# Prompt attention of a hybrid decoder step: where the first head pair's weights are fetched, and a loop over head pairs written out

## The chip, the cores and the metric

One core of a Trainium2 chip runs the whole program: TensorE (PE) multiplies, VectorE (DVE), ScalarE (ACT) and GpSimd (POOL) do the elementwise work, SyncE (SP) issues most of the transfers. The metric is the device time of one execution in microseconds; the median of three runs counts.

## The reference

One inference step of a two-layer trunk. Layer 0 is multi-head latent attention, layer 1 a gated recurrence; each has its own input and output projection. What matters here is layer 0 for the prompt (1,024 tokens; 64 sample tokens travel along in the same tiles):

```python
u = h @ w_in                                            # first_projection
q_a, kv_a, k_pe, z = split(u, [512, 768, 832])
q = (rmsnorm(q_a, g_q) @ w_qb).reshape(B, T, 8, 192)    # 8 heads, 128 + 64 columns each
q_nope, q_pe = q[..., :128], q[..., 128:]
q_lat = einsum('bthn,chn->bthc', q_nope, w_uk)
ckv, kpe = rmsnorm(kv_a, g_kv), rope(k_pe, pos)
s = (q_lat . ckv + rope(q_pe) . kpe) * SM_SCALE         # causal over the prompt
p = softmax(s)
out = (((p @ ckv) @ w_uv) * silu(z)) @ w_o
```

All data are float32.

## The kernel before

The program runs in parts, each a block of five instruction streams (one per engine) that are synchronised by counted semaphores. Between two parts all engines meet at a barrier, and the semaphores are cleared (`part_over`, L1950 to L1953). The order of the work on each engine is the order in which it is written; nothing is planned at run time.

**Layer 0's projection** (`first_projection`, L290 to L642) computes 15 feature blocks of 128 columns of `w_in` on PE. Each is 96 matmuls, since weights and inputs are split into a high and a low part and three products are added (`split_matmul`, L77 to L81). Python loops write this stream out in full. ACT evacuates a block (L396) and splits the weights (L390), DVE makes the low part (L456), SP loads the weights two blocks ahead (`load`, L334). Between the blocks lie small tasks; the normalisation of `q_a` and of the latent `ckv` ends with DVE L481, which counts the semaphore `normed` to 6. The scratch tiles of these tasks (`s0`, `s2`, `s3`) lie in `arena`.

**Prompt attention** (`prompt_attention`, L666 to L978) takes the heads in four pairs. The weights of one pair are four pieces of `w_qb` (`w_q`) and one piece each of `w_uk` and `w_uv`; they lie in `arena`, in a single buffer, where the projection had its scratch tiles. SP loads pair 0 first (`load(0)`, L727), and each later pair as soon as PE has finished with the weights of the one before it (L729). For each pair PE

- transposes `w_uk` (L893), which ACT copies (L759);
- projects the pair's queries and keys (L885, through `project`) and values (L908), with ACT and DVE splitting the results into high and low parts (L764, L774, L812);
- runs 16 steps of scores (L79 to L81, L928, L929, L932), transposes of the probabilities (L943) and products with the values (L956), with DVE and ACT doing the softmax (L840 to L850, L782, L793) and DVE the gate (L857);
- at the end waits for the last of each (L976 to L978).

The four pairs are a loop of the machine on PE, ACT and DVE, with a counter in a register; SP loops over pairs 1 to 3. Before its loop PE waits for the rope keys' high and low parts (`kpe_hh`, `kpe_ll`), made by ACT L755 and DVE L808, which the scores read. In the loop it waits for the weights (`wkv_in`, `wq_in`).

Of the kernel before, what the change touches and what calls it, by code (L numbers as in the profile page):

```python
# [22 lines left out]
ds = bass.ds  # L23

P = 128
# [4 lines left out]
T = NP + NS  # L30
TQ = T // 4
NT = 9
H, NOPE, ROPE, VD = 8, 128, 64, 128
QL, KVL = 512, 256
QC, VC = QL // P, KVL // P
HQ = NOPE + ROPE
# [250 lines left out]
                turn_mod(NF - 1).then_inc(modt_done, 1)  # L287


def first_projection(nc, bank, io, k, u_T, a, arena, c_T, w, outs):  # L290


# [4 lines left out]
    with ExitStack() as ctx:  # L297
        sb = lambda n, shape, dt=F32: ctx.enter_context(nc.sbuf_tensor(n, shape, dt))
        sem = k["semaphore"]
# [8 lines left out]
        part = lambda at, n: arena[:, at:at + n]  # L308
# [14 lines left out]
        table_in, sq_done, sum_done, ms_done, std_done = (sem(n) for n in ("table_in", "lat_sq", "lat_sum", "lat_ms", "lat_std"))  # L323
        normed, own_d, rope_d, kpe_done = (sem(n) for n in ("lat_normed", "lat_own", "lat_rope", "kpe_done"))
        pages_in, pages_d, pages_p = sem("pages_in"), sem("pages_d"), sem("pages_p")
        rows_turned, rows_kept = sem("rows_turned"), sem("rows_kept")
        rows_stored = [sem(f"rows_stored{b}") for b in range(NBUF)]
        region = lambda r: bank[:, 4 * r:4 * r + 4, :]
        n_rows = lambda t: P if t < NT - 1 else NS
# [1 line left out]
        with nc.Block() as block:  # L331
            @block.sync
            def _(sp):
                def load(i):  # L334
                    if i >= 4:
                        sp.wait_ge(w_hi_done, i - 3)
                        sp.wait_ge(w_lo_done, i - 3)
                    sp.dma_start(w_raw[:, i % 2, :, :], in0_weights(io, i)).then_inc(w_in[i % 2], 16)

                def load_ada(n):  # L340
                    if n:
                        sp.wait_ge(ada_ps, n)
                    col = 512 * (ADA[n] % 6)
                    sp.dma_start(w_ada, io["w_ada"][ADA[n] // 6].rearrange("(k p) f -> p k f", p=P)[:, :, col:col + 512]).then_inc(ada_in, 16)

                def store(t):
                    n, b = n_rows(t), t % NBUF
                    sp.wait_ge(rows_kept, t + 1)
                    ckv = outs[2][0, 0] if t < NT - 1 else outs[4][0].rearrange("b t c -> (b t) c")
                    pe_ = outs[3][0, 0] if t < NT - 1 else outs[5][0].rearrange("b t c -> (b t) c")  # L350
                    at = slice(P * t, P * t + P) if t < NT - 1 else slice(0, NS)
                    sp.dma_start(ckv[at, :], rows_out[0:n, b, 0:KVL]).then_inc(rows_stored[b], 16)
                    sp.dma_start(pe_[at, :], rows_out[0:n, b, KVL:]).then_inc(rows_stored[b], 16)

                load(2)
                load(3)
                load_ada(0)
                for layer in range(2):
                    sp.dma_start(gate_b[:, layer, :], io["b_ada"][layer:layer + 1, 2 * D:3 * D].broadcast_to([1 + NB, D])
                                 ).then_inc(gate_b_in, 16)  # L360
                sp.wait_ge(lo_done, KC)
                sp.dma_start(a["cos"], io["cos"]).then_inc(table_in, 16)
                sp.dma_start(a["sin"], io["sin"]).then_inc(table_in, 16)
                sp.dma_start(page_rows, io["page_table"].rearrange("b (g r) -> (b g) r", r=GP)).then_inc(pages_in, 16)
                sp.dma_start(bias_rows, io["b_ada"][1:2, 0:2 * D].rearrange("l (k p) -> (l k) p", p=P)).then_inc(bias_in, 16)
                load(4)
                for i in range(5, N):
                    load(i)
                    if i - 4 < NF:
                        load_ada(i - 4)  # L370
                    for t in {10: range(0, 4), 12: range(4, 8), 13: range(8, 9)}.get(i, ()):
                        store(t)
                for b in range(NBUF):
                    sp.wait_ge(rows_stored[b], 32 * 3)

            @block.gpsimd
            def _(pool):
# [288 lines left out]
def prompt_attention(nc, bank, io, k, u_T, a, g_mid):  # L666
# [7 lines left out]
    NPAIR, U, STEPS, GROUPS = H // 2, 9, 16, 24  # L674
    with ExitStack() as ctx:
        sb = lambda n, shape, dt=F32: ctx.enter_context(nc.sbuf_tensor(n, shape, dt))
        sem = k["semaphore"]
        at = 2 * T
        def early(cols, inner):

            nonlocal at
            at += cols
            return a["page0"][:, at - cols:at].rearrange("p (a b) -> p a b", b=inner)

        w_q = early(QC * 2 * HQ, 2 * HQ)
        w_uk, w_uv = early(VC * 2 * P, 2 * P), early(VC * 2 * P, 2 * P)
        w_uk_T = early(2 * KVL, KVL)
        pe_hi = early(NP, NP)[:, 0, :].bitcast(F32R)
        q_s = early(2 * NS, NS)
# [9 lines left out]
        wq_in, wkv_in = sem("wq_in"), sem("wkv_in")  # L699
# [4 lines left out]
        ckv_first, kpe_hi, kpe_lo = sem("ckv_first"), sem("kpe_hi"), sem("kpe_lo")  # L704
# [6 lines left out]
        with nc.Block() as block:  # L711
            @block.sync
            def _(sp):
                def load(pr):

                    for h in range(2):
                        for at, col, n in ((NOPE * h, 0, NOPE), (2 * NOPE + ROPE * h, NOPE, ROPE)):
                            sp.dma_start(w_q[:, :, at:at + n], io["a_w_qb"][0].rearrange("(k p) f -> p k f", p=P)[
                                :, :, ds(pr * 2 * HQ + (HQ * h + col), n)]).then_inc(wq_in, 16)
                    for w, name in ((w_uk, "a_w_uk"), (w_uv, "a_w_uv")):  # L720
                        sp.dma_start(w[:], io[name][0].rearrange("(k p) h n -> p k (h n)", p=P)[:, :, ds(pr * 2 * P, 2 * P)]
                                     ).then_inc(wkv_in, 16)

                def spill(z, spilled):
                    sp.dma_start(g_mid[ds(z, 2)].rearrange("c p t -> p c t"), u_T[:, ds(z + Z_M, 2), 0:NP]).then_inc(spilled, 16)

                load(0)  # L727
                with sp.Fori(1, NPAIR) as pr:
                    sp.wait_ge(unit, pr * U)  # L729
                    load(pr)  # L730
                    sp.wait_ge(o_out, pr * 8)
                    spill((pr - 1) * 2, spilled)
                sp.wait_ge(d_ev, NPAIR * D_N)
                for pr in range(2):
                    copy_queries(sp, a, pr, qr_in)
                sp.wait_ge(o_out, NPAIR * 8)
                spill(2 * NPAIR - 2, last_spilled)
                sp.wait_ge(spilled, 16 * (NPAIR - 1))
                sp.wait_ge(last_spilled, 16)
                sp.wait_ge(qr_in, 16 * 32 * 2)  # L740
                sp.wait_ge(kpe_first, 16 * 4)
                sp.wait_ge(ckv_first, 16 * 4)
# [11 lines left out]
            def _(act):  # L754
                act.activation(a["kpe_hh"][:], a["kpe"][:, 0:NP], ACT.Copy).then_inc(kpe_hi, 1)  # L755
                act.activation(a["kpe_s"], a["kpe"][:, NP:T], ACT.Copy).then_inc(kpe_hi, 1)
                with act.Fori(0, NPAIR) as pr:
                    act.wait_ge(unit, pr * U + 1)
                    act.activation(w_uk_T[:].rearrange("p h c -> p (h c)"), bank[:, 0, :], ACT.Copy).then_inc(a_ev, 1)  # L759
                    act.wait_ge(unit, pr * U + 2)  # L760
# [43 lines left out]
            def _(dve):  # L804
# [1 line left out]
                dve.wait_ge(qpe_zero, 1)  # L806
                dve.wait_ge(kpe_hi, 1)
                dve.tensor_tensor(a["kpe_ll"][:], a["kpe"][:, 0:NP], a["kpe_hh"][:].bitcast(F32), ALU.subtract).then_inc(kpe_lo, 1)  # L808
                with dve.Fori(0, NPAIR) as pr:
                    def low(u, a_n, out, ps, hi):  # L810
                        dve.wait_ge(a_ev, pr * A_N + a_n)
                        dve.tensor_tensor(out, ps, hi.bitcast(F32), ALU.subtract).then_inc(d_ev, 1)  # L812
# [60 lines left out]

            @block.tensor
            def _(pe):
                pe.wait_ge(kpe_hi, 2)
                pe.wait_ge(kpe_lo, 1)
                with pe.Fori(0, NPAIR) as pr:
                    pe.wait_ge(wkv_in, pr * 32 + 32)

                    def project(u, weights, x, nch, cols):
                        r = region(u)
# [10 lines left out]
                            mm = pe.transpose(bank[:, 0, KVL * h + P * c:KVL * h + P * c + P], w_uk[:, c, P * h:P * h + P], k["ident"][:])  # L893
                    mm.then_inc(unit, 1)

                    pe.wait_ge(wq_in, pr * 64 + 64)
                    project(1, lambda c: w_q[:, c, 2 * NOPE:2 * HQ], q_a, QC, TQ)
                    pe.wait_ge(a_ev, pr * A_N + 1)
                    project(0, lambda c: w_q[:, c, 0:NOPE], q_a, QC, TQ)
# [18 lines left out]
                    def scores(s):  # L918
                        h, i, b = s // 8, s % 8, s % 2
                        if s >= 2:  # L920
                            pe.wait_ge(e_done, pr * STEPS + (s - 1))
                        q = slice(P * i, P * i + P)
                        for n0 in range(0, length(s), 512):
                            n = min(512, length(s) - n0)
                            last = n0 + n == length(s)
                            out, l = bank[:, 2 * b + n0 // 512, 0:n], slice(n0, n0 + n)
                            split_matmul(pe, out, q_hi[:, h, q], q_lo[:, h, q], k_hi[:, h, l], k_lo[:, h, l], True, False)
                            pe.matmul(out, q_stack[:, h, q], a["kpe_hh"][:, l], start=False, stop=False)  # L928
                            mm = pe.matmul(out, q_stack[:, h, q], a["kpe_ll"][:, l], start=False, stop=not last)  # L929
                            if last:  # L930

                                mm = pe.matmul(out[:, n - P:n], k["ident_b"][:], k["mask"][:], start=False, stop=True)  # L932
                        mm.then_inc(s_done, 1)
# [12 lines left out]
                    def values(bp):  # L946
# [9 lines left out]
                            mm = pe.matmul(bank[:, 6 + bp % 2, q], v_all[:, j, v], p_T[:, j, q], start=(j == 0), stop=(j == top))  # L956
                        mm.then_inc(pv_done, 1)

                    scores(0)

                    for h in range(2):
# [1106 lines left out]
```

## Time and profile before

| | us |
|---|---|
| median of 3 runs | 1508.87 |
| lowest, highest run | 1508.86, 1511.88 |
| the profiled execution, device time | 1512.69 |
| its span, first to last instruction | 1510.9 |
| layer 0's projection, about | 61 to 294.5 |
| prompt attention, about | 296.4 to 688 |
| PE busy | 1389.7 (92% of the span) |
| mean granted TensorE clock | 0.962 of full speed |

The times in the rows count from the first instruction of the span. A row of the timeline gives start and duration; in square brackets stands how long the engine had been idle before it, and who released it. Matmuls overlap, so that the step from one start to the next is what one costs, and the ends are modelled. PEld is the load of a matmul's stationary operand, SPq the issue of a transfer on SP.

### The profile page before, as it was taken

Reading aid. Unit: us, or ns where it says so; the run is one execution under the profiler, and the core shown is the slowest. Engines: PE = TensorE matmul, PEld = TensorE weight load, DVE = VectorE, ACT = ScalarE, POOL = GpSimd, SP = SyncE. Lnnn points to the kernel's source line nnn. Section 1 sums busy time; section 2 is a strip of 40 time slices with the busy share of each in tenths; the row PEclk is TensorE's granted clock in tenths of the full one; section 3 lists DMA queues with packets and bytes.
Section 4 is the critical chain, followed back from the end, with each engine's and each line's share of the span. In section 5 each row is a group of like instructions: output and inputs, shape, how many; then the busy total and the mean of one; then the engine's idle time right before and its main releaser. Section 6 shows DMA issues by size and latency. Waiting matters only on the chain. (4 is left out here: it accounts for less than half of the span.)

```text
span 1510.9 us, 25310 instructions
## 1 busy us (share of the span) xinstructions
PE 1389.7 (92%) x10572; PEld 1111.2 (74%) x10572; DVE 718.4 (48%) x1010; ACT 517.8 (34%) x742; POOL 173.6 (11%) x159
## 2 busy tenths in 40 slices
PE   4799999799999999997999999979977999999996
PEld 2598889778787787873555555547857999997784
DVE  2424114025255252547887888622217678642432
ACT  4321221124344243341222222233334466732432
POOL 0400000000000001002222223001120000121121
PEclk8699999999999999997999999989988999999999
DMA  9434631101010012217587877344413110011422
GB/s 319 150 122 136 223 102 31 29 7 36 28 35 0 28 35 83 107 39 307 222 316 299 316 281 280 141 124 154 140 45 85 56 43 29 29 43 53 160 84 70
DMA packets 102819, 180.69 MB, mean 120 GB/s; under 512 B 14757, under 2 KB 68907, under 8 KB 94538
## 3 DMA queue, kind: packets, MB, share of 16 engines
q1 hardware_dynamic: 88906, 95.50, 20.1%
q0 software_dynamic: 13824, 83.89, 14.5%
q8 instruction: 69, 1.13, 0.3%
q14 instruction: 20, 0.16, 0.0%
HBM read 162.10 MB, written 14.65 MB: 117 GB/s over the span
## 5 line engine op out<-in xcount | busy, mean ns | idle before, releaser
L79 PE MATMUL bank<-lru_x_hi,lru_w_hi 128*128 128x272 f32 x512 | 149.4, 292 | 1.1 <-DVE lru_x_lo L1850 1.1
L81 PE MATMUL bank<-lru_x_hi,lru_w_lo 128*128 128x272 f32 x512 | 149.0, 291 | 0.0
L80 PE MATMUL bank<-lru_x_lo,lru_w_hi 128*128 128x272 f32 x512 | 148.3, 290 | 0.0
L79 PE MATMUL bank<-in_x_hi,in_w_hi 128*128 128x272 f32 x480 | 142.5, 297 | 5.3 <-DVE in_x_lo L489 5.3
L1256 PE MATMUL bank<-u_T,q_rows 32*64 32x512 f32 x2560 | 145.9, 605 | 0.0
L81 PE MATMUL bank<-in_x_hi,in_w_lo 128*128 128x272 f32 x480 | 140.3, 292 | 0.0
L80 PE MATMUL bank<-in_x_lo,in_w_hi 128*128 128x272 f32 x480 | 139.6, 291 | 0.0
L79 PE MATMUL bank<-out_w_hi,out_g_hi 128*128 128x512 f32 (+1 forms) x288 | 115.1, 400 | 11.8 <-DVE out_w_lo L1497 11.8
L885 PE MATMUL bank<-u_T,arena 128*128 128x272 f32 (+1 forms) x512 | 120.4, 395 | 3.1 <-DVE q_lo L812 3.1
L885 PEld LDWEIGHTS bank<-u_T,arena 128*128 128x128 f32 x512 | 98.3, 193 | 23.3 <-DVE q_lo L812 4.8
L81 PE MATMUL bank<-out_w_hi,out_g_lo 128*128 128x512 f32 (+1 forms) x288 | 114.0, 396 | 0.0
L80 PE MATMUL bank<-out_w_lo,out_g_hi 128*128 128x512 f32 (+1 forms) x288 | 113.9, 395 | 0.0
L1256 PEld LDWEIGHTS bank<-u_T,q_rows 32*64 32x64 f32 x2560 | 55.7, 136 | 78.8 <-issue 78.8
L79 PEld LDWEIGHTS bank<-in_x_hi,in_w_hi 128*128 128x128 f32 x480 | 91.8, 191 | 13.2 <-issue 7.4
L1131 ACT ACTIVATE u_T<-bank 128x512 f32<-128x512 f32 x64 | 34.8, 594 | 189.4 <-PE bank L1266 189.4
L79 PEld LDWEIGHTS bank<-lru_x_hi,lru_w_hi 128*128 128x128 f32 x512 | 97.2, 190 | 1.3 <-issue 1.2
L80 PEld LDWEIGHTS bank<-lru_x_lo,lru_w_hi 128*128 128x128 f32 x512 | 97.4, 190 | 0.0
L81 PEld LDWEIGHTS bank<-lru_x_hi,lru_w_lo 128*128 128x128 f32 x512 | 97.2, 190 | 0.0
L1162 DVE STREAM_TRANSPOSE u_T<-ckv_pages 128x1024 f32<-128x1024 f32 x80 | 92.4, 1212 | 8.7 <-PE bank L1256 8.7
L80 PEld LDWEIGHTS bank<-in_x_lo,in_w_hi 128*128 128x128 f32 x480 | 91.9, 191 | 0.1
L81 PEld LDWEIGHTS bank<-in_x_hi,in_w_lo 128*128 128x128 f32 x480 | 91.7, 191 | 0.0
L1010 POOL DMA_INDIRECT u_T<-in_cache_kpe,arena x32 | 30.2, 945 | 526.4 <-DMA g_mid<-u_T 515.1
(278 smaller groups left out, 2646.6 us busy)
## 6 DMA issues: line engine op xcount, KB each, us to landing
u_T<-in_w_ada SPq DMA_DIRECT2D x12, 2048.0 KB, 9.7
in_w_raw<-in_a_w_in SPq DMA_DIRECT2D x15, 512.0 KB, 4.2
lru_w_raw<-in_r_w_in SPq DMA_DIRECT2D x15, 512.0 KB, 4.0
x_tiles<-in_x_prompt SPq DMA_DIRECT2D x8, 512.0 KB, 10.8
g_mid<-u_T SPq DMA_DIRECT2D x4, 1024.0 KB, 4.0
out_w_raw<-in_a_w_o SPq DMA_DIRECT2D x8, 512.0 KB, 6.2
u_T<-g_mid SPq DMA_DIRECT2D x8, 512.0 KB, 6.1
out_x_in<-in_x_prompt SPq DMA_DIRECT2D x8, 512.0 KB, 4.8
```

The costliest lines, as they stand in the source:

```text
L79: pe.matmul(out, w_hi, x_hi, start=start, stop=False)
L80: pe.matmul(out, w_hi, x_lo, start=False, stop=False)
L81: return pe.matmul(out, w_lo, x_hi, start=False, stop=stop)
L885: mm = pe.matmul(r[:, q, 0:cols], weights(c), x[:, c, cols * q:cols * q + cols], start=(c == 0), stop=(c == nch - 1))
L1010: pool.indirect_dma_start(u_T[:, 8 + 2 * (x % 2) + s, 0:NP], None, io["cache_kpe"][0].rearrange("n (q j) c -> (n q) (j c)", q=PPP), bass.I ...
L1131: act.activation(probT(q), bank[:, PT_BANK + q % 2, :], ACT.Copy).then_inc(pt_sb, 1)
L1162: dve.transpose(k_T(n, s).rearrange("p (j e) -> p j e", e=ROPE), src).then_inc(kt_set[s], 1)
L1256: mm = pe.matmul(bank[half, r, :], qr[rows, pr % 2, cb, half], keys, start=(cp == 0 and hb == 0), stop=(cp == CPS - 1 and hb == 1), tile_p ...
```

## The change

The loads of one pair become a function of the file, `load_head_weights`, and the place of the weights in `arena` another, `head_weights`. Pair 0's six loads are issued by SP at the end of `first_projection`, behind a new wait for `normed` at 6, and SP waits for them (`heads_in`) at that part's end. The loops over pairs become Python loops on SP, ACT, DVE and PE, so that each pair has instructions of its own, with constants where a register stood. PE waits for weights in pairs 1 to 3 only, and its waits for the rope keys stand before pair 0's first scores.

```diff
+def load_head_weights(sp, io, a, pr, wq_in, wkv_in):
+    w_q, w_uk, w_uv = head_weights(a)
+    for h in range(2):
+        for at, col, n in ((NOPE * h, 0, NOPE), (2 * NOPE + ROPE * h, NOPE, ROPE)):
+            first = pr * 2 * HQ + HQ * h + col
+            sp.dma_start(w_q[:, :, at:at + n], io["a_w_qb"][0].rearrange("(k p) f -> p k f", p=P)[:, :, first:first + n]).then_inc(wq_in, 16)
+    for w, name in ((w_uk, "a_w_uk"), (w_uv, "a_w_uv")):
+        sp.dma_start(w, io[name][0].rearrange("(k p) h n -> p k (h n)", p=P)[:, :, pr * 2 * P:pr * 2 * P + 2 * P]).then_inc(wkv_in, 16)
...
@@ first_projection, SP
+                sp.wait_ge(normed, VC + QC)
+                load_head_weights(sp, io, a, 0, heads_in, heads_in)
                 for b in range(NBUF):
                     sp.wait_ge(rows_stored[b], 32 * 3)
+                sp.wait_ge(heads_in, 16 * 6)
...
@@ prompt_attention, SP
-                load(0)
-                with sp.Fori(1, NPAIR) as pr:
+                for pr in range(1, NPAIR):
                     sp.wait_ge(unit, pr * U)
-                    load(pr)
+                    load_head_weights(sp, io, a, pr, wq_in, wkv_in)
                     sp.wait_ge(o_out, pr * 8)
                     spill((pr - 1) * 2, spilled)
...
@@ ACT and DVE
-                with act.Fori(0, NPAIR) as pr:
+                for pr in range(NPAIR):
...
-                with dve.Fori(0, NPAIR) as pr:
+                for pr in range(NPAIR):
...
@@ PE
-                pe.wait_ge(kpe_hi, 2)
-                pe.wait_ge(kpe_lo, 1)
-                with pe.Fori(0, NPAIR) as pr:
-                    pe.wait_ge(wkv_in, pr * 32 + 32)
+                for pr in range(NPAIR):
+                    if pr:
+                        pe.wait_ge(wkv_in, pr * 32)
...
-                    pe.wait_ge(wq_in, pr * 64 + 64)
+                    if pr:
+                        pe.wait_ge(wq_in, pr * 64)
...
+                    if pr == 0:
+                        pe.wait_ge(kpe_hi, 2)
+                        pe.wait_ge(kpe_lo, 1)
                     scores(0)
```

## Rows read from the trace of the kernel before

**Rows 1.** The page: busy time by engine; busy tenths in 40 slices.

```profile
PE 1389.7 (92%) x10572; PEld 1111.2 (74%) x10572; DVE 718.4 (48%) x1010; ACT 517.8 (34%) x742; POOL 173.6 (11%) x159
...
PE   4799999799999999997999999979977999999996
```

**Rows 2.** Timeline, 293.5 to 306: start, duration, engine, line, output and inputs, count, idle before.

```profile
294.16 0.29 PE L81 MATMUL bank<-in_x_hi,in_w_lo 128*128 128x272 f32 x1
294.49 1.08 ACT L396 ACTIVATE u_T<-bank 128x1088 f32<-128x1088 f32 x1 [11.02 <-PE bank L81]
296.46 2.03 SPq L718 DMA_DIRECT2D arena<-in_a_w_qb  x4
296.48 1.06 ACT L755 ACTIVATE kpe_hh<-arena 128x1024 fp32r<-128x1024 f32 x1 [0.91 <-PEq L1952]
296.64 0.48 DVE L805 MEMSET qpe_blocks<- 128x512 f32 x1 [23.08 <-PEq L1952]
...
297.64 1.23 DVE L808 TENSOR_TENSOR kpe_ll<-arena,kpe_hh 128x1024 fp32r<-128x1024 f32 x1 [0.52 <-ACT kpe_hh L755]
297.70 1.28 ACT L759 ACT_TABLE_LOAD   x1
298.53 0.51 SPq L721 DMA_DIRECT2D arena<-in_a_w_uk  x1
299.08 0.47 SPq L721 DMA_DIRECT2D arena<-in_a_w_uv  x1
...
304.01 1.12 PE L893 MATMUL bank<-c_ident,arena 128*128 128x128 f32 x4 [9.56 <-DMA arena<-in_a_w_uv]
```

**Rows 3.** Timeline, end of the projection on DVE and SP, 236 to 300.

```profile
241.02 5.14 DVE L481 SCALAR_TENSOR_TENSOR u_T<-u_T,feat,arena 128x1088 f32<-128x1088 f32 x4
...
248.00 0.40 SPq L338 DMA_DIRECT2D in_w_raw<-in_a_w_in  x1
```

**Rows 4.** Stretches: length, busy time of each engine, granted clock, DMA share, GB/s.

```profile
299.50:304.00 4.50, 0.00 (x0) 0.00 (x0) 0.00 (x0) 0.00 (x0) 0.00 (x0) 0.50 0.69 194
304.00:309.70 5.70, 5.69 (x15) 4.53 (x16) 0.00 (x0) 0.60 (x1) 0.00 (x0) 0.50 0.00 0
309.80:322.10 12.30, 12.30 (x55) 10.22 (x54) 0.00 (x0) 1.08 (x1) 0.00 (x0) 1.00 0.00 0
400.67:416.00 15.33, 15.32 (x69) 12.82 (x70) 0.00 (x0) 1.68 (x2) 0.00 (x0) 1.00 0.17 68
...
494.54:588.42 93.88, 88.07 (x468) 74.72 (x468) 39.51 (x87) 35.66 (x69) 0.00 (x0) 1.00 0.08 25
```

**Rows 5.** Timeline, 400 to 436: the turn from pair 0 to pair 1.

```profile
399.73 0.42 DVE L857 TENSOR_TENSOR u_T<-bank,u_T 128x256 f32 x1 [5.68 <-PE bank L956]
...
400.68 0.66 PE L893 MATMUL bank<-c_ident,arena 128*128 128x128 f32 x4 [1.09 <-DVE u_T L857]
...
417.26 1.29 DVE L812 TENSOR_TENSOR q_lo<-bank,q_hi 128x1088 fp32r<-128x1088 f32 x1 [17.11 <-ACT arena L765]
...
418.60 7.60 PE L885 MATMUL bank<-u_T,arena 128*128 128x272 f32 x32 [0.77 <-DVE q_lo L812]
```

**Rows 6.** Waits of PE in one pair, 494.54 to 588.42: total, times, longest.

```profile
PE bank L956 <- ACT p_T L793: 1.9, 3, 0.8
PE bank L79 <- DVE qlat_T L862: 1.2, 1, 1.2
PE bank L893 <- DVE u_T L857: 1.1, 1, 1.1
```

**Rows 7.** Three other short idles of PE: the stretch behind each with its clock.

```profile
1025.19:1026.85 1.66, 0.00 (x1) 0.01 (x1) 1.23 (x1) 0.34 (x1) 0.00 (x0) 1.00 1.04 306
1026.85:1030.00 3.15, 3.15 (x14) 2.61 (x15) 1.22 (x1) 0.00 (x0) 0.00 (x1) 1.00 0.05 16
...
997.00:998.73 1.73, 0.00 (x1) 0.03 (x1) 0.69 (x1) 0.00 (x0) 0.00 (x0) 1.00 0.00 0
...
999.20:1002.60 3.40, 3.40 (x5) 0.71 (x4) 0.00 (x0) 0.00 (x0) 0.00 (x0) 0.50 0.86 273
...
1402.00:1405.40 3.40, 3.40 (x10) 2.64 (x9) 3.37 (x3) 2.95 (x3) 0.00 (x0) 0.51 1.04 413
```

**Rows 8.** Timeline of PE, 1388 to 1406: the third idle and the matmuls after it.

```profile
1400.86 0.50 PE L79 MATMUL bank<-out_w_hi,out_g_hi 128*128 128x512 f32 x1 [2.29 <-DVE out_w_lo L1497]
...
1403.12 0.63 PE L80 MATMUL bank<-out_w_lo,out_g_hi 128*128 128x512 f32 x1
1403.55 0.63 PE L81 MATMUL bank<-out_w_hi,out_g_lo 128*128 128x512 f32 x1
...
1405.54 0.39 PE L80 MATMUL bank<-out_w_lo,out_g_hi 128*128 128x512 f32 x1
1405.77 0.39 PE L81 MATMUL bank<-out_w_hi,out_g_lo 128*128 128x512 f32 x1
```

**Rows 9.** Instruction fetches (packets, MB), 61:294 and 294:681; projection's busy time; its start.

```profile
q8 instruction: 14, 0.23, 0.4%
...
q8 instruction: 3, 0.05, 0.1%
...
61.00:294.00 233.00, 227.20 (x1698) 208.36 (x1698) 70.27 (x66) 52.19 (x55) 13.19 (x16) 0.97 0.36 113
...
L79 PE MATMUL bank<-in_x_hi,in_w_hi 128*128 128x272 f32 x480 | 142.5, 297 | 5.3 <-DVE in_x_lo L489 5.3
```

**Rows 10.** The page: the shortest load of a constant, KB and us to landing.

```profile
c_ident<-in_ident SPq DMA_DIRECT2D x1, 64.0 KB, 1.8
```

**Rows 11.** Timeline of ACT, 345 to 350: the first exponential of pair 0.

```profile
346.16 1.02 ACT L774 ACTIVATE k_hi<-bank 128x1024 fp32r<-128x1024 f32 x1 [2.43 <-PE bank L885]
348.87 0.37 ACT L782 ACTIVATE prob<-bank,att_stat 128x128 f32<-128x128 f32 x1 [1.68 <-DVE att_stat L843]
```

More of the change, by code:

```diff
@@ L287, in _, with head_weights @@
                 turn_mod(NF - 1).then_inc(modt_done, 1)
+def head_weights(a):
+    part = lambda at, cols, inner: a["page0"][:, 2 * T + at:2 * T + at + cols].rearrange("p (a b) -> p a b", b=inner)
+    return part(0, QC * 2 * HQ, 2 * HQ), part(QC * 2 * HQ, VC * 2 * P, 2 * P), part(QC * 2 * HQ + VC * 2 * P, VC * 2 * P, 2 * P)
+def load_head_weights(sp, io, a, pr, wq_in, wkv_in):
[6 more added lines that the diff above has]
+        sp.dma_start(w, io[name][0].rearrange("(k p) h n -> p k (h n)", p=P)[:, :, pr * 2 * P:pr * 2 * P + 2 * P]).then_inc(wkv_in, 16)
 def first_projection(nc, bank, io, k, u_T, a, arena, c_T, w, outs):
@@ L325, in first_projection @@
         pages_in, pages_d, pages_p = sem("pages_in"), sem("pages_d"), sem("pages_p")
-        rows_turned, rows_kept = sem("rows_turned"), sem("rows_kept")
+        rows_turned, rows_kept, heads_in = sem("rows_turned"), sem("rows_kept"), sem("heads_in")
         rows_stored = [sem(f"rows_stored{b}") for b in range(NBUF)]
@@ L677, in prompt_attention @@
         sem = k["semaphore"]
-        at = 2 * T
+        w_q, w_uk, w_uv = head_weights(a)
+        at = 2 * T + QC * 2 * HQ + 2 * VC * 2 * P
         def early(cols, inner):
@@ L683, in early @@
             return a["page0"][:, at - cols:at].rearrange("p (a b) -> p a b", b=inner)
-        w_q = early(QC * 2 * HQ, 2 * HQ)
-        w_uk, w_uv = early(VC * 2 * P, 2 * P), early(VC * 2 * P, 2 * P)
         w_uk_T = early(2 * KVL, KVL)
@@ L713, in _ @@
             def _(sp):
[L714 to L722, printed above, removed]
                 def spill(z, spilled):
                     sp.dma_start(g_mid[ds(z, 2)].rearrange("c p t -> p c t"), u_T[:, ds(z + Z_M, 2), 0:NP]).then_inc(spilled, 16)
-                load(0)
-                with sp.Fori(1, NPAIR) as pr:
+                for pr in range(1, NPAIR):
                     sp.wait_ge(unit, pr * U)
-                    load(pr)
+                    load_head_weights(sp, io, a, pr, wq_in, wkv_in)
                     sp.wait_ge(o_out, pr * 8)
```

## Prediction, made before the changed kernel was run

> **What bounds the kernel now.** I read the page first: PE is busy for 92% of the span, and of its 40 slices all but the first and the last stand at 7 to 9 tenths [rows 1]. So the end is set by PE's stream, and an edit is worth what it takes out of PE's idle time or of the time at a low clock; the other engines matter where PE waits for them. Second, the timeline around the edited places. The last matmul of the projection ends at 294.45, and PE's next work, the transposes of `w_uk`, starts at 304.01: 9.56 us of idle, released by the load of `w_uv` [rows 2]. That load is the last of six, issued one behind the other from 296.46 to 299.55. Third, the stretches with their clock: at 299.5 the granted clock has fallen to 0.50 (1.2 GHz), PE having been idle for 5 us, and it stays there until 309.7, although PE is busy from 304.01 on [rows 4]. Fourth, PE's waits in a whole pair: the largest are three of 0.6 on average for ACT's evacuation, 1.2 for DVE L862, and 1.1 at the turn of the loop [rows 6]. The edits touch the first idle and the turns; the rest of the program is as before.
>
> **Part 1, weights early and wait moved.** The barrier lets ACT go at 296.48, SP at 296.46 and DVE at 296.64 [rows 2]. PE waits there for the same barrier, and in the changed kernel it needs nothing else: the inputs of the projection are long normalised, the weights are in. I take 296.5 for its start, bounds 296.46 and 296.64. Removed: 304.01 - 296.5 = 7.5 us (7.4 to 7.55). Both edits are needed for it. With the loads early but the rope keys' wait in its old place, PE would start behind DVE L808, at 297.64 + 1.23 = 298.87, which keeps 2.4 of the 7.5; with the wait moved alone nothing is won, since the loads land last. At its new place, ahead of pair 0's first scores, the wait costs nothing: PE has over 30 us of projections before it.
>
> The moved loads: SP issues six transfers (2.03 + 0.51 + 0.47 = 3.0 us of issue [rows 2]) behind the wait for `normed`. The last of DVE's four L481 ends at 246.16, and SP's last load of the projection is issued at 248.00, so that this wait holds SP for nothing and nothing is queued behind it but the part's last waits [rows 3]. Issue then runs from 248.4 to 251.4, and with the 4.5 us from the last issue's end to PE's start as its landing (304.01 - 299.55) all is in by 256: 38 us ahead of the projection's end, which is the cover. If the cover were gone, the barrier itself would wait, and the old stall would be back. No other transfer is near on SP's queue; on POOL nothing is passed.
>
> What is late next? PE's second task after the transposes needs no evacuation; the third waits for ACT L759. ACT's two copies of the rope keys and its table load run to 298.98 [rows 2], the copy of 0.6 us to 299.6, and PE reaches that wait only after the transposes and the first 32 of the 64 projecting matmuls, half of a stretch of 15.3 us [rows 4], at about 304. Covered. Written out, ACT may load its table elsewhere: at the latest before the first exponential, where ACT is idle for 1.68 us and the load takes 1.28 [rows 2, 11]. I take zero, bounds 0 and 1.3 us once.
>
> **Part 2, the clock.** Transposes and first projections take 5.70 + 12.4 = 18.1 us in pair 0 (304.01 to 322.11) and 15.3 in pair 1, at full clock throughout [rows 4]. So the idle costs 2.8 us more behind its end. What remains is an idle of 296.5 - 294.45 = 2.05 us. Of the idles of this size that begin at 2.4 GHz three are shown: after 1.66 us the clock stayed; after 1.73 and 2.29 us it fell to 1.2 GHz for a stretch of 3.4 us [rows 7, 8]. I take it that it falls once here too. Price: in the low stretch the steps are 0.43 us, behind it 0.23 [rows 8]; 3.4 us hold 8 steps, which at full clock take 1.8: 1.6 us lost. Net 2.8 - 1.6 = 1.2 us won, bounds 0 (a stretch as long as the old one under work) and 2.8 (no fall).
>
> **Part 3, the loops.** At the turn, DVE's gate ends at 400.15 and PE's transposes start at 400.68, 0.53 us later; inside a pair a PE wait on DVE ends 0.05 after DVE (417.26 + 1.29 = 418.55, then 418.60) [rows 5]. The difference, 0.48, is the turn of PE's loop. Three turns lie on the path: 3 x 0.48 = 1.4 us. Leaving the loop is off it, since the part ends with SP's spill. Bounds: 0, and 3 x 1.1 = 3.3 if the whole idle went. The wait on DVE L862 [rows 6] may lose some hundredths where a register operation stood; I count nothing. The turns of ACT and DVE lie under their own idle (DVE 5.68 before L857). Advanced Engine Details and Errata of the Trainium skill, section Control Flow Timing, gives a compare-and-branch about 108 ns; by that the three turns would be worth 0.3 and the sum 9.0.
>
> **Sum.** 7.5 + 1.2 + 1.4 = 10.1 us. Off the profiled execution's 1512.69 (span 1510.9 and 1.8 around it) this gives 1502.6. That execution is 3.8 above the median; off the median of 1508.87, it gives **1498.8**, my forecast. One of the three runs was 3.0 higher, and the changed kernel's median may fall on that level: 1501.8.
>
> **Rivals.**
> - *The clock stays.* For it speaks the 1.66 us idle, between dense matmuls as here; against it the other two. It gives 1508.87 - 11.7 = 1497.2.
> - *The turn is no branch.* If the 0.48 is the time of the waits at a pair's end, which the written-out code keeps, part 3 gives nothing: 1500.2. Against it: nothing is late at 400.15 but DVE.
> - *It doesn't do what it says.* The six loads land after the projection and hold the barrier; only the turns are won: 1507.5. The 38 us of cover speak against it.
> - *Slower: the code is fetched.* Between 294 and 681 PE's code took 3 packets, over four pairs; in the projection, 1,698 matmuls and as many weight loads took 14, some 243 instructions each [rows 9]. A pair has 2 x 468 [rows 4], 3.9 packets; written out, three more pairs fetch 12 more. If PE stood still for each as long as the shortest load of a constant takes (1.8 us [rows 10]), 21.6 us would be lost against 10.1 won: 1520.4. It decides from 0.84 us per packet. Against it: in the projection PE ran 227.2 of 233 us, and one wait of 5.3 explains the rest but 0.5: under 0.04 us per packet, with packets every 17 us where a pair wants one every 24 [rows 9]. Runtime: NRT & Kernel Launch of the Trainium skill, section Instruction fetch mechanics, says that code is prefetched in sequence and that a taken branch out of the held window must fetch before it goes on. By that each turn would cost a fetch; the trace shows none for PE's turns, whose body seems to stay in the buffer.
>
> **How the numbers follow.** Chances: forecast 0.45, clock stays 0.35, turn gives nothing 0.08, loads not early 0.04, slower 0.03; 0.05 is spread over starts some us late, up to 1504. Low end of the range: the clock stays and the whole idle at the turns goes, 7.5 + 2.8 + 3.3 = 13.6, 1495.3. High end: 7.4 won and nothing else gives 1501.5, and the upper level of the runs 1501.8, so 1502. About 3 us (0.2%) is what a measurement here can tell from no change: faster by more 0.93, within 0.04, slower by more 0.03.
>
> **What the changed profile would show.** Right: six loads on SP from about 248.4; PE's L893 within 0.2 us of the barrier, near 296.5; a low stretch of at most 3.4 us behind it, and its first 64 projecting matmuls between 14.8 and 16.5 us; turns with PE idle 0.6 instead of 1.1; some 12 more fetch packets in the attention, with no PE idle beside them. Wrong: a PE wait on ACT L759 or on a table load; PE idle at regular distances in pairs 1 to 3; a turn still at 1.1. The prediction fails if PE's start is held by something that the old stall hid, or if the written-out stream loses more than 0.84 us at each fetch.

## The result, and the profile after

Beside the kernel before on the same chip, the changed kernel took 1495.89 us against 1509.36 (medians of six runs each, 1494.3 to 1498.87 and 1507.87 to 1513.79): a ratio of 0.9904, 95% interval 0.9889 to 0.9919. Of the 1508.87 us that the forecast started from this is 1494.4, a gain of 14.5 us (12.2 to 16.8) where 10.1 was forecast; the range began at 1495.3. The direction was right, the size was not. The profiled execution took 1498.87, its span is 1497.1.

The timeline of the changed kernel, 247 to 315 (start, duration, engine, line, count, idle before). L302 to L304 issue pair 0's weights; L900 is the old L893, L892 the old L885, L763 the old L755, L816 the old L808, L767 the copy behind the old table load of L759:

```profile
247.70 0.40 SPq L355 DMA_DIRECT2D in_w_raw<-in_a_w_in  x1
248.14 2.72 SPq L302 DMA_DIRECT2D arena<-in_a_w_qb  x4
250.91 0.79 SPq L304 DMA_DIRECT2D arena<-in_a_w_uk  x1
251.74 0.47 SPq L304 DMA_DIRECT2D arena<-in_a_w_uv  x1
...
293.86 0.29 PE L81 MATMUL bank<-in_x_hi,in_w_lo 128*128 128x272 f32 x1
...
296.19 1.06 ACT L763 ACTIVATE kpe_hh<-arena 128x1024 fp32r<-128x1024 f32 x1 [0.93 <-PEq L1963]
296.22 0.63 PE L900 MATMUL bank<-c_ident,arena 128*128 128x128 f32 x4 [2.07 <-PEq L1963]
296.68 14.83 PE L892 MATMUL bank<-u_T,arena 128*128 128x272 f32 x64
297.31 0.58 ACT L767 ACTIVATE arena<-bank 128x512 f32<-128x512 f32 x1
297.36 1.22 DVE L816 TENSOR_TENSOR kpe_ll<-arena,kpe_hh 128x1024 fp32r<-128x1024 f32 x1 [0.52 <-ACT kpe_hh L763]
```

SP issues the six loads directly behind the projection's last one, to 252.2, and they land 4.5 to 4.8 us after their issue, the last by 256.3. PE starts 0.03 us after ACT: its idle of 9.56 us [rows 2] is 2.07, released by the barrier. The first 64 projecting matmuls take 14.83 us, all at full clock. No table load stands on ACT's way to L767.

The same stretches with busy times (PE, PEld, DVE, ACT, POOL), granted clock, DMA share and GB/s. The first is the start of pair 0, the second a whole pair, from one start to the next:

```profile
296.22:314.33 18.11, 17.24 (x77) 14.14 (x78) 3.26 (x4) 3.93 (x6) 0.00 (x0) 1.00 0.00 0
481.89:574.72 92.83, 87.85 (x468) 74.79 (x469) 39.22 (x87) 34.34 (x68) 0.00 (x0) 1.00 0.08 26
```

The clock stays at 1.00, the 2.4 GHz level, where before it stood at 0.50 for 10.2 us [rows 4]. And a pair lasts 92.83 us instead of 93.88 [rows 4]: 1.05 less, of which a turn without a loop was to give 0.48. PE's idle times within one such pair, all over 0.1 us, with the turn at its end (L964 is the old L956, L951 the old L943):

```profile
499.88 7.57 PE L892 MATMUL bank<-u_T,arena 128*128 128x272 f32 x32 [0.87 <-DVE q_lo L820]
524.61 0.41 PE L79 MATMUL bank<-k_hi,q_hi 128*128 128x384 f32 x1 [1.15 <-ACT prob L790]
540.64 2.65 PE L964 MATMUL bank<-p_T,v_all 128*128 128x256 f32 x12 [0.16 <-ACT p_T L801]
564.64 2.65 PE L964 MATMUL bank<-p_T,v_all 128*128 128x256 f32 x12 [0.74 <-ACT p_T L801]
568.66 1.09 PE L951 MATMUL bank<-c_ident,prob 128*128 128x128 f32 x8 [0.61 <-DVE prob L858]
570.50 3.51 PE L964 MATMUL bank<-p_T,v_all 128*128 128x256 f32 x16 [0.74 <-ACT p_T L801]
574.72 0.30 PE L900 MATMUL bank<-c_ident,arena 128*128 128x128 f32 x1 [0.72 <-DVE u_T L865]
```

And the same seven in the kernel before (an eighth, of 0.13 us in front of L943 at 557.62, is gone after):

```profile
512.48 7.60 PE L885 MATMUL bank<-u_T,arena 128*128 128x272 f32 x32 [0.77 <-DVE q_lo L812]
537.25 0.43 PE L79 MATMUL bank<-k_hi,q_hi 128*128 128x384 f32 x1 [1.17 <-DVE qlat_T L862]
553.41 2.64 PE L956 MATMUL bank<-p_T,v_all 128*128 128x256 f32 x12 [0.24 <-ACT p_T L793]
577.75 2.64 PE L956 MATMUL bank<-p_T,v_all 128*128 128x256 f32 x12 [0.82 <-ACT p_T L793]
581.95 1.09 PE L943 MATMUL bank<-c_ident,prob 128*128 128x128 f32 x8 [0.80 <-ACT p_T L793]
583.85 3.50 PE L956 MATMUL bank<-p_T,v_all 128*128 128x256 f32 x16 [0.81 <-ACT p_T L793]
588.43 0.33 PE L893 MATMUL bank<-c_ident,arena 128*128 128x128 f32 x1 [1.07 <-DVE u_T L857]
```

The turn falls from 1.07 to 0.72. The rest is small and everywhere: 0.19 at L943, 0.07 or 0.08 at each L956, 0.13 at the one that vanished, 0.02 at L79, against 0.10 more at the wait for `q_lo`. In sum the idle falls from 5.81 to 4.99, and PE's busy time in the pair from 88.07 [rows 4] to 87.85.

**Where the time went.** From the projection's end (294.45 before, 294.15 after) to the first matmul of the decode part (689.13, 673.28) the trace has 394.68 and 379.13 us: 15.6 less. Four terms are the change's:

| | us |
|---|---|
| PE's start, 9.56 - 2.07 | 7.5 |
| clock behind it: pair 0 96.67 (304.01 to 400.68) against 93.88, now 92.82 against 92.83 | 2.8 |
| three turns, 1.08 on average to 0.72 | 1.1 |
| within the pairs, 0.66 in each of four | 2.6 |
| sum | 14.0 |

The other 1.5 us lie at the stage's end and are chance. SP's wait for the last spill (from issue to landing), before and after:

```profile
SPq L742 <- DMA g_mid<-u_T: 5.2, 1, 5.2
```

```profile
SPq L750 <- DMA g_mid<-u_T: 3.5, 1, 3.5
```

In each of these two traces one of the four spills takes 1.7 us longer than the other three: in that of before it was the last, on which the decode part waits; in that of after the first, on which nobody does. In the traces of all nine experiments but one that edits this spill, PE's idle there is 6.0 to 6.4 us, as in the changed kernel (6.42), against 7.92 in that trace of before. Outside the attention the largest difference is layer 0's output projection, 140.9 before and 142.5 after; over the other traces it lies between 139.0 and 143.6 with no edit near it.

### The profile page after: what moved, and what is told of

Same layout as the page of the kernel before. It is cut to its first block and busy times, and to the rows that moved or that the text cites. A ratio compares the mean times of both kernels' runs of the same rounds, so it can differ in the third digit from the quotient of the medians.

```text
span 1497.1 us, 24702 instructions
## 1 busy us (share of the span) xinstructions
PE 1388.0 (93%) x10572; PEld 1111.6 (74%) x10572; DVE 717.4 (48%) x1010; ACT 513.7 (34%) x739; POOL 173.3 (12%) x159
## 5 line engine op out<-in xcount | busy, mean ns | idle before, releaser
L79 PE MATMUL bank<-lru_x_hi,lru_w_hi 128*128 128x272 f32 x512 | 149.6, 292 | 1.4 <-DVE lru_x_lo L1861 1.4
L79 PE MATMUL bank<-in_x_hi,in_w_hi 128*128 128x272 f32 x480 | 142.6, 297 | 5.3 <-DVE in_x_lo L509 5.3
L79 PE MATMUL bank<-out_w_hi,out_g_hi 128*128 128x512 f32 (+1 forms) x288 | 115.7, 402 | 11.9 <-DVE out_w_lo L1508 11.9
L892 PE MATMUL bank<-u_T,arena 128*128 128x272 f32 (+1 forms) x512 | 117.9, 390 | 3.5 <-DVE q_lo L820 3.5
L892 PEld LDWEIGHTS bank<-u_T,arena 128*128 128x128 f32 x512 | 96.9, 190 | 22.5 <-issue 5.1
L79 PEld LDWEIGHTS bank<-in_x_hi,in_w_hi 128*128 128x128 f32 x480 | 92.0, 192 | 13.2 <-issue 7.4
L79 PEld LDWEIGHTS bank<-lru_x_hi,lru_w_hi 128*128 128x128 f32 x512 | 97.4, 190 | 1.6 <-issue 1.5
```

What stands on the lines that cost most here:

```text
L79: pe.matmul(out, w_hi, x_hi, start=start, stop=False)
L892: mm = pe.matmul(r[:, q, 0:cols], weights(c), x[:, c, cols * q:cols * q + cols], start=(c == 0), stop=(c == nch - 1))
```

## The experiments

Each run has its own kernel before beside it on the same chip. Medians of the kernel before were 1510.13 for the first four experiments (22 runs, 1504.6 to 1514.1) and 1509.46 for the next four (13 runs, 1503.05 to 1512.36); beside the ninth one run took 1510.93. With runs that far apart, the traces decide on terms of one or two us: the stretch of the attention repeats to 0.03 us between two traces of the changed kernel, while the time of the whole moves.

**1. The loads early, the loops kept.** Part 1 alone, in the kernel before; SP counts `wkv_in` and `wq_in` up once in place of `load(0)`, so that PE's looped waits stand as they were.

```diff
+                sp.wait_ge(normed, VC + QC)
+                load_head_weights(sp, io, a, 0, heads_in, heads_in)
...
+                sp.wait_ge(heads_in, 16 * 6)
...
-                load(0)
+                sp.sem_inc(wkv_in, 32)
+                sp.sem_inc(wq_in, 64)
...
-                pe.wait_ge(kpe_hi, 2)
-                pe.wait_ge(kpe_lo, 1)
                 with pe.Fori(0, NPAIR) as pr:
...
+                    pe.wait_ge(kpe_hi, 2)
+                    pe.wait_ge(kpe_lo, 1)
                     scores(0)
```

> The kernel before with the weights of pair 0 fetched in the projection and the rope keys' wait moved ahead of the scores (there in every pair, with constants); the loops stay. My theory, from the two traces: the start is worth 7.5 us and the clock 2.8 (or 1.2 where it falls once), so PE's idle at the start is 2.1 us instead of 9.6, the median falls by 8.7 to 10.3, to about 1499 to 1500.6, and a pair still lasts 93.9 with 1.1 us of idle at the turn. Rival: the shorter pairs of the changed kernel (92.8) come from the earlier start, by another course of the clock or of the transfers; then pairs last 92.8 here too and the median falls by 13 to 14.

Measured: 1502.5 us (9 runs), a ratio of 0.9951 (0.9934 to 0.9969), 7.4 us. Its start, and its stretches of pair 0's beginning and of pair 2:

```profile
296.23 0.65 PE L912 MATMUL bank<-c_ident,arena 128*128 128x128 f32 x4 [2.31 <-SPq L747]
...
296.23:314.36 18.13, 17.36 (x77) 14.19 (x78) 3.16 (x4) 5.10 (x7) 0.00 (x0) 1.00 0.00 0
484.14:578.00 93.86, 88.05 (x469) 74.72 (x469) 39.51 (x87) 35.66 (x69) 0.00 (x0) 1.00 0.08 25
```

Start and clock come with this part alone: 7.25 and 2.8 us in the trace (pair 0 takes 93.90). PE starts 0.24 us later than after the whole change, since it waits for SP's counting up. The clock stayed at full behind 2.31 us of idle. The pairs stay at 93.9, and the turns at 1.1, one of the three at 1.25. The median's 7.4 is below the 8.7 to 10.3 that were expected and below the trace's 10.0, which lies at the end of the interval (4.7 to 10.0); the trace is that of the slowest of the nine runs (1505.15), in which the output projection took 143.6 us against 140.9. Why the median shows less than the trace is open.

**2. The loops written out, nothing else.**

```diff
-                with sp.Fori(1, NPAIR) as pr:
+                for pr in range(1, NPAIR):
...
-                with act.Fori(0, NPAIR) as pr:
+                for pr in range(NPAIR):
...
-                with dve.Fori(0, NPAIR) as pr:
+                for pr in range(NPAIR):
...
-                with pe.Fori(0, NPAIR) as pr:
+                for pr in range(NPAIR):
```

> The kernel before with the loops over pairs written out on SP, ACT, DVE and PE, all else in place. My theory: three turns shrink by 0.37 us each (PE idle 1.09 to 0.72) and each of four pairs by another 0.66, so that pairs last 92.8 and the median falls by 3.7 us, to about 1505.6; the start keeps its 9.6 us of idle and its low clock. Rival: only the turns are won, 1.1 us (1508.3), pairs without the turn last as long as before. Second rival: fetched code stalls PE, and the time does not fall.

Measured: 1504.56 us (12 runs), 0.9964 (0.9945 to 0.9982), 5.4 us. Start and pair 2:

```profile
301.76 1.08 PE L893 MATMUL bank<-c_ident,arena 128*128 128x128 f32 x4 [9.29 <-DMA arena<-in_a_w_uv]
...
490.30:583.14 92.84, 87.84 (x468) 74.72 (x469) 39.23 (x87) 34.34 (x68) 0.00 (x0) 1.00 0.09 26
```

The old idle is there, and the pairs are as short as after the whole change. So 3.7 us (1.1 and 2.6) belong to writing out, whatever the weights do. The parts add up: 10.0 and 3.7 in the traces are 13.7 of the 14.0, and SP's counting in experiment 1 is most of the rest.

**3 to 5. One loop at a time.** DVE's, PE's or ACT's loop alone becomes a Python loop; one execution each.

```diff
-                with dve.Fori(0, NPAIR) as pr:
+                for pr in range(NPAIR):
```

> The kernel before with DVE's loop alone written out. My theory: what a pair loses besides the turn is the register operation in front of DVE's gate, which sits between the product with the values and the division that PE's transposes wait for at the end of each head; so this kernel alone wins about 0.4 of the 0.66 us in a pair (PE's wait on the way to L943 shorter by 0.1 to 0.2, twice), and PE's idle at the turn falls by about 0.1 at most: a pair lasts 93.4. Rival: the gain is PE's own sequencer, which has register operations between its waits and its matmuls; then a pair lasts 93.9 here.

> The kernel before with PE's loop alone written out. My theory: the turn loses its branch, 0.3 to 0.4 us, and the waits in a pair lose what PE's register operations took in front of L956 (0.07 each), some 0.2; a pair lasts 93.3. Rival: all of the 1.04 us of a pair is PE's: a pair lasts 92.8 here.

> The kernel before with ACT's loop alone written out. My theory: nothing PE waits for follows a register operation of ACT in a pair, and ACT's turn lies under 4 us of its own idle; a pair lasts 93.8 to 93.9 and PE's idle at the turn stays at 1.1. Rival: the 0.04 us a pair that DVE's and PE's loops leave of the 1.04 (0.46 and 0.71 alone, more than the whole together) shows that the gains overlap, and ACT has a share of 0.1 to 0.3 too: a pair of 93.6 to 93.8.

Measured in the traces (times of single executions, 1506.97, 1500.89 and 1505.4 us, say nothing at this size): pairs of 93.43 with DVE's loop out, of 93.17 with PE's, of 93.87 with ACT's, and turns of 0.98, 0.84 and 1.1. ACT has no share. Inside a pair, DVE's loop first, in the next fence PE's:

```profile
534.06 0.44 PE L79 MATMUL bank<-k_hi,q_hi 128*128 128x384 f32 x1 [1.06 <-ACT prob L782]
...
574.40 2.64 PE L956 MATMUL bank<-p_T,v_all 128*128 128x256 f32 x12 [0.82 <-ACT p_T L793]
578.50 1.09 PE L943 MATMUL bank<-c_ident,prob 128*128 128x128 f32 x8 [0.69 <-DVE prob L850]
...
584.87 0.33 PE L893 MATMUL bank<-c_ident,arena 128*128 128x128 f32 x1 [0.97 <-DVE u_T L857]
```

```profile
531.08 0.41 PE L79 MATMUL bank<-k_hi,q_hi 128*128 128x384 f32 x1 [1.15 <-DVE qlat_T L862]
...
571.20 2.65 PE L956 MATMUL bank<-p_T,v_all 128*128 128x256 f32 x12 [0.74 <-ACT p_T L793]
575.33 1.09 PE L943 MATMUL bank<-c_ident,prob 128*128 128x128 f32 x8 [0.72 <-DVE prob L850]
...
581.52 0.63 PE L893 MATMUL bank<-c_ident,arena 128*128 128x128 f32 x4 [0.86 <-DVE u_T L857]
```

DVE's loop out takes 0.11 off L79, off L943 and off the turn each, and nothing off L956. PE's takes 0.08 off L956 and L943 and 0.25 off the turn (mean of three: 0.84 against 1.08; 0.3 to 0.4 were expected). At L943 and at the turn the two add up to what the whole change shows. At L79 they don't: DVE's 0.11 is not seen again after the change.

What lies between a release and PE's start can be read as well, since the trace holds the register, branch and wait instructions in PE's stream (PEldq; count, shortest, median and longest ns, first and last start). First the kernel before, then the changed one, each with the ACT copies that release the fourth row of the two lists of seven above:

```profile
576.75 0.87 ACT L793 ACTIVATE p_T<-bank 128x512 f32<-128x512 f32 x2 [1.09 <-PE bank L943]
L951 PEldq ALU_OP  x20: 32/32/32, 371.7 to 677.6; - x20
L878 PEldq COMPARE_BRANCH  x4: 76/214/229, 400.3 to 681.9; - x4
```

```profile
563.72 0.87 ACT L801 ACTIVATE p_T<-bank 128x512 f32<-128x512 f32 x2 [1.18 <-PE bank L951]
L911 PEldq EVENT_SEMAPHORE  x4: 51/51/51, 314.1 to 592.6; - x4
L989 PEldq EVENT_SEMAPHORE  x4: 51/51/51, 388.8 to 667.4; - x4
L886 PEldq EVENT_SEMAPHORE  x3: 51/51/51, 388.9 to 574.6; - x3
```

Before, a register operation (L951) takes ACT's release, and L956 starts 0.13 us after ACT's end (577.62 to 577.75). After, as with PE's loop alone written out, the matmul's weight load waits itself, and 0.05 us are left (564.59 to 564.64). That is the 0.08 of each such wait. It is not the branch, of which a pair has one, at L878. Writing out does not always help: at the wait for `q_lo` PE's code has a wait instruction of its own after the change (L911), and 0.15 us lie between DVE's end and PE's start where 0.05 did [rows 5]; at L79 another one takes ACT's release, which is why DVE's 0.11 is not seen there.

**6. The wait for the rope keys back in front.** The changed kernel with that wait ahead of pair 0:

```diff
+                pe.wait_ge(kpe_hi, 2)
+                pe.wait_ge(kpe_lo, 1)
                 for pr in range(NPAIR):
...
-                    if pr == 0:
-                        pe.wait_ge(kpe_hi, 2)
-                        pe.wait_ge(kpe_lo, 1)
                     scores(0)
```

> The changed kernel with PE's wait for the rope keys back in front of the first pair. My theory: PE starts when DVE has made the low part, 2.4 us later, and its idle of 4.5 us is long enough for the granted clock to fall, as it fell 5 us after the projection's end in the kernel before; the first 64 projecting matmuls then take 1.6 to 2.8 us longer, and the attention lasts 4.0 to 5.2 us longer than in the changed kernel, so that the median is 9 to 10 us under the kernel before. Rival: the clock stays at 2.4 GHz, and only the 2.4 us are lost (11.5 under the kernel before).

Measured: 1498.54 us (6 runs), 0.9931 (0.9906 to 0.9955). PE's start, and the stretch behind it:

```profile
298.10 0.95 PE L902 MATMUL bank<-c_ident,arena 128*128 128x128 f32 x4 [4.59 <-DVE kpe_ll L816]
...
298.30:301.70 3.40, 3.40 (x11) 2.71 (x10) 0.00 (x0) 0.60 (x1) 0.00 (x0) 0.51 0.00 0
```

PE stands idle for 4.59 us instead of 2.07, waiting for DVE's `kpe_ll`, and the clock falls behind it for 3.4 us: the first 64 projecting matmuls take 16.23 us instead of 14.83, and the transposes before them 0.3 more. So moving that wait is worth 2.5 us, and 1.7 more for the clock. The trace of this run has two more such stretches inside pairs, at 342.7 and 622.6, each just behind PE's usual wait of 1.15 us at L79, which the other pairs have too; of the other traces only that of experiment 5 has one (at 343.1, at the same place). They cost 1.3 us each here, so that the attention lasts 6.8 us longer than in the changed kernel where 4.0 to 5.2 were expected. What brings them is open.

**7 and 8. The last spill in three pieces, and the changed kernel again.** What is left at the end of the stage is PE's 6.42 us, in which SP stores 1 MB once the last gate is done. In experiment 7 the first head is stored with 768 columns of the second after the seventh gate, and the last 256 columns after the eighth. Experiment 8 is the changed kernel itself, beside it.

```diff
-                sp.wait_ge(o_out, NPAIR * 8)
-                spill(2 * NPAIR - 2, last_spilled)
+                cut = NP - 2 * P
+                for t0, t1, done in ((0, cut, NPAIR * 8 - 1), (cut, NP, NPAIR * 8)):
+                    sp.wait_ge(o_out, done)
+                    z = 2 * NPAIR - 1
+                    if t0 == 0:
+                        sp.dma_start(g_mid[z - 1], u_T[:, z - 1 + Z_M, 0:NP]).then_inc(last_spilled, 16)
+                    sp.dma_start(g_mid[z, :, t0:t1], u_T[:, z + Z_M, t0:t1]).then_inc(last_spilled, 16)
...
-                sp.wait_ge(last_spilled, 16)
+                sp.wait_ge(last_spilled, 16 * 3)
```

> The changed kernel with the last pair's store of the gated values in three transfers: one head whole and the other's first 768 columns once the seventh of eight gates is done, the last 256 columns once the eighth is. The part's end waits for that store, PE idle for 6.0 to 6.4 us in five of six traces. My theory: the last transfer is an eighth of the bytes and lands some 2 us after its issue instead of 4, so that PE's idle between attention and decode falls to about 4.3 us and the median by 2 us against the changed kernel beside it. Rival: the wait is for the barrier and the issue, or the small transfer lands no earlier; then the idle stays above 5.5.

> The changed kernel once more, for a second trace and beside the split store. My theory: PE's start 2.07 us behind the projection; pairs of 92.8; PE idle before the decode 6.0 to 6.4, since the 7.9 of the kernel before was one late transfer engine by chance. The clock behind the idle of 2.07 us may fall once: if it does, the first 64 projecting matmuls take 16.3 us or more instead of 14.8. Rival: the clock never falls there, and stays in this trace and in the split store's.

Measured: 1493.28 us (6 runs, 1491.61 to 1496.03), 0.9909 (0.9885 to 0.9934), and 1496.56 us (6 runs, 1490.46 to 1498.76), 0.9922 (0.9895 to 0.9949). The last gate, its store and PE's first decode matmul in experiment 7:

```profile
666.75 0.42 DVE L870 TENSOR_TENSOR u_T<-bank,u_T 128x256 f32<-128x256 f32 x1 [5.43 <-PE bank L969]
667.20 0.33 SPq L750 DMA_DIRECT2D g_mid<-u_T  x1
...
670.60 0.39 PE L1247 MATMUL bank<-kpe_new_pair,qpe_blocks 128*128 128x8 f32 x2 [3.88 <-ACT kpe_new_pair L1118]
```

The idle is 3.88 instead of 6.42, 2.5 us less; the medians point the same way, but the runs of the two overlap, so that the whole shows this only as unresolved. Experiment 8 repeats the changed kernel's attention within 0.03 us (379.16 against 379.13), with PE idle for 2.07 at its start and the same 14.83 us behind it, although the projection ended at 288.89 and not at 294.15.

**9. DVE's loop kept, the gate's address fixed.** Beside an instruction whose address depends on the loop's counter, DVE's stream has a register operation. In the kernel before, it is this operation (at L857) that carries the gate's wait (written in L855), and the gate follows it 0.10 us later:

```profile
L857 DVEq FUSED_REGOPS  x32: 57/57/81, 355.2 to 681.3; - x32
```

Here the gate multiplies by the rope keys and writes to a tile of its own, so that its address is the same in every pair; the gated output is left out.

```diff
-                        z = u_T[:, ds(pr * 2 + (Z_M + h), 1), q0:q0 + 2 * P].rearrange("p o t -> p (o t)")
-                        dve.tensor_tensor(z, bank[:, 6 + bp % 2, 0:2 * P], z, ALU.mult).then_inc(o_out, 1)
+                        z = a["kpe_hh"][:, q0:q0 + 2 * P].bitcast(F32)
+                        dve.tensor_tensor(gated[:], bank[:, 6 + bp % 2, 0:2 * P], z, ALU.mult).then_inc(o_out, 1)
```

> The kernel before with all its loops; only DVE's gate reads and writes places that are the same in every pair (it multiplies by the rope keys and keeps the product in a tile of its own, so the gated output is left out). With that the register operation that computed the gate's address, and that stood between the gate and its wait, is gone: 8 instructions fewer on DVE in the loop's body. Theory (the time won inside a pair is that of register operations that take a semaphore's wait ahead of the engine's instruction): pairs near 93.45 us as with DVE's loop written out, the turn near 1.0 us idle, and PE's idle in front of the transposes behind a gate 0.18 us shorter, all with the loops kept. Rival (what the written-out code wins is its being without branches, or its supply of instructions): pairs stay at 93.88 and the turn at 1.1.

Measured in the trace (one execution, 1509.35 us): pairs of 93.54, a turn of 0.98. The seventh gate on DVE in the kernel before, then here, with PE's waits for it and for the end of the pair:

```profile
580.53 0.42 DVE L857 TENSOR_TENSOR u_T<-bank,u_T 128x256 f32 x1 [2.03 <-PE bank L956]
```

```profile
577.31 0.42 DVE L857 TENSOR_TENSOR att_gated<-bank,kpe_hh 128x256 f32<-128x256 f32 x1 [1.92 <-PE bank L956]
...
578.73 1.09 PE L943 MATMUL bank<-c_ident,prob 128*128 128x128 f32 x8 [0.69 <-DVE prob L850]
...
585.11 0.33 PE L893 MATMUL bank<-c_ident,arena 128*128 128x128 f32 x1 [0.97 <-DVE att_gated L857]
```

DVE starts its gate 0.11 us earlier, so its next product (`prob`) is ready earlier, and PE's wait at L943 falls from 0.80 to 0.69; the turn falls by 0.10 and the small wait of 0.13 goes. That is 0.34 of the 0.45 us that DVE's written-out loop gives, with the loop kept; the missing 0.11 is the one at L79, where the copy to `qlat_T` still has its register address. So these three quarters of DVE's share are not the branch's.

## Why the prediction was right and wrong

**The start: right.** 7.5 us were forecast and 7.5 came. The loads were issued where the sum put them, and the cover was the 38 us of the text (256.3 to 294.15). Both edits were needed, as the text said: with the wait in front (experiment 6) PE starts behind `kpe_ll`, 2.5 us later, where the text has 2.4.

**The table load: right.** It is gone from the way to the first evacuation, and PE's wait at the first scores is not longer than before (1.15 against 1.17). The run with ACT's loop out alone shows no share of ACT's.

**The clock: wrong.** The step that failed is "I take it that it falls once here too". It didn't: in all four traces with this start idle for 2.07 or 2.31 us (the changed kernel twice, experiments 1 and 7) the granted clock stays at 1.00, and the whole 2.8 us come back instead of 1.2. Of the three idles in [rows 7] the text went by the two with a fall. One of these follows on the decode part, the other comes 10 us behind another idle, of 3.4 us; the one without a fall lay between dense matmuls, as here, and would have been the nearest row, as the first rival said. That the surroundings decide is argued, not shown, and the falls behind 1.15 us at L79 in experiments 5 and 6 show that an idle between dense matmuls is no guarantee either. That the clock can fall at this place is shown by experiment 6, after 4.59 us; one fall cost 1.7 us there, so that the price, 1.6, was right.

**The turn: the size half right, the step wrong.** "The difference, 0.48, is the turn of PE's loop": 0.37 is what three turns gave each, and of that about 0.1 is DVE's (experiments 3 and 9) and 0.25 PE's (experiment 4). The 0.05 us of the wait inside a pair is not reached: from the gate's end (574.04 + 0.42) to PE's start at 574.72 there remain 0.26 us, in which the trace has two wait instructions, one behind the other (L989, the pair's last wait, and L886, the next pair's first). Before, about 0.5 us lay there, with a register operation, the branch and a second register operation. So the step that failed is that a written-out turn waits no longer than a wait inside a pair. The Trainium skill, Advanced Engine Details and Errata, section Control Flow Timing, gives about 108 ns for a compare-and-branch. The trace has 76 ns for PE's where the loop is left and more than 200, up to 229, in the three turns (median of all four 214), so that here the measurement decides, and a measured turn is the price to use.

**Inside the pairs: wrong, the largest miss.** "May lose some hundredths where a register operation stood; I count nothing" left out 0.66 us a pair, 2.6 in all. The text looked at one wait (L862) alone and gave it no price; but register operations stand all along a pair, wherever an address or a count depends on the counter, and at all but one of the eight waits of PE something was won by writing out one engine's loop or the other's. On DVE experiment 9 shows the cause at three of four waits, 0.10 to 0.11 us each, and these three stay; the fourth, at L79, is argued from the same register address. On PE experiment 4 shows the size, some 0.08 us at a wait, and the trace what went: a register operation that took the release ahead of the weight load, 0.13 us from release to start against 0.05. PE's register operation taken away with the loop kept wasn't tried. PE's busy time, 0.22 less in a pair, goes with PE's loop too (87.88 with it alone written out, 88.03 with DVE's); what it is made of is open.

**The rivals.** The clock's stay was the right one, at 0.35 behind the forecast's 0.45. With it the forecast would have been 1497.2, and with the 2.6 us inside the pairs and 1.1 instead of 1.4 for the turns 1494.9, beside the 1494.4 by the ratio. "The turn is no branch" holds for DVE's 0.1. The slower case, by code fetches, didn't come: between 294 and the end of the attention 15 packets of instructions are fetched instead of 3 [rows 9], the 12 more that were forecast,

```profile
q8 instruction: 15, 0.25, 0.3%
```

and the seven idles above, the same in every pair, leave none for them. The Trainium skill, Runtime: NRT & Kernel Launch, section Instruction fetch mechanics, says that code is prefetched in sequence; the trace agrees, with 12 more packets and no idle of PE beside them.

**The range.** Its low end took the clock's stay and all of the idle at the turns, 13.6 us. The sum that came is 14.0: the 2.6 us inside the pairs, a term put at nothing without a reason, took it out of the range. The forecast also started from one trace whose end of the stage was 1.5 us late by chance; that moved none of its terms.

## What to carry to other kernels

Price a loop of the machine not only at its turn: look in its body for waits of the engines that set the time, at which a register operation stands between the release and the work, and count about 0.1 us for each that lies on the path (0.08 on PE, 0.11 on DVE here), until a run says otherwise. An address that is the same in every round took it away on DVE. Code that is written out did so where the engine's own instruction then carries the wait, and not where a wait instruction of its own came in its place. And where a short idle may or may not let the clock fall, keep both in the range.

## What the runs showed that was not expected

- A stage's end that waits for one transfer moved by 1.5 us between two traces: one of four stores of 1 MB was 1.7 us longer in each of them, once the one on the path. A term of that size read from a single trace should be looked up in a second.
- The kernel's time moves by several us in stages without any edit: layer 0's projection ended between 288.9 and 294.5 in these traces, and its output projection took from 139.0 to 143.6 us. With such runs the stretch of the edited stage told apart what medians of six to twenty runs didn't.
